# A hybrid decoder trunk whose front-stage products run in f32 instead of as pairs of f16 halves

**Profile.** How to read it: one execution, slowest core, us unless ns; L and a number is a source line. 1 busy time by engine, 2 the same in 40 slices (tenths; PEclk the granted TensorE clock), 3 DMA queues, 4 the chain that set the end, 5 groups by cost and what they waited for, 6 DMA issues and landing times.

```text
span 1621.9 us, 22749 instructions
## 1 busy us (share of the span) xinstructions
PE 1480.3 (91%) x9186; PEld 820.4 (51%) x9186; DVE 551.9 (34%) x714; ACT 515.6 (32%) x608; POOL 2.3 (0%) x7
## 2 busy tenths in 40 slices
PE   5999999979999989889779999999799999898895
PEld 4678678844334423323266785887443343333331
DVE  5639655651110111011165486456401110110102
ACT  6558767430001000000074586774300001000000
POOL 0000000000000000000000000000000000000000
PEclk9999999989999999999979999999899999999998
DMA  9635642887999999999937156348699999999994
GB/s 305 216 105 181 224 144 96 324 308 324 427 428 427 426 428 428 429 426 427 405 117 260 67 203 222 133 163 321 222 414 427 428 425 428 428 428 427 428 428 193
DMA packets 88048, 512.52 MB, mean 316 GB/s; under 512 B 13136, under 2 KB 13264, under 8 KB 63104
## 3 DMA queue, kind: packets, MB, share of 16 engines
q1 hardware_dynamic: 87360, 508.88, 77.8%
q10 hardware_dynamic: 576, 2.10, 0.3%
HBM read 509.92 MB, written 1.05 MB: 315 GB/s over the span
## 4 chain that ended last, share of the span: by engine, by line
PE 69%; DMA 19%; DVE 4%; issue 4%; ACT 3%; SPq 1%; DVEq 0%; ACTq 0%
PE bank L915 28%; PE bank L623 18%; DMA ring<-in_w_e_gate 10%; PE bank L639 9%; DMA area<-in_w_e_gate 5%; DMA ring<-in_w_e_down 4%; PE bank L902 3%; PE bank L594 3%; PE bank L876 3%; PE bank L790 2%; PE bank L819 1%; DVE ring L441 1%; PE bank L721 1%; ACT ring L994 0%; DMA ring<-in_w_in 0%
## 5 line engine op out<-in xcount | busy, mean ns | idle before, releaser
L915 PE MATMUL bank<-ring,area 128*64 128x512 f32 x1952 | 434.4, 597 | 38.6 <-DMA ring<-in_w_e_down 16.9
L623 PE MATMUL bank<-xT,ring 128*128 128x256 f16 x2688 | 304.4, 275 | 10.0 <-ACT xacc L1088 3.1
L915 PEld LDWEIGHTS bank<-ring,area 128*64 128x64 f32 x1952 | 137.7, 137 | 312.4 <-issue 256.2
L623 PEld LDWEIGHTS bank<-xT,ring 128*128 128x128 f16 x2688 | 261.7, 99 | 52.0 <-issue 5.1
L441 DVE SCALAR_TENSOR_TENSOR ring<-ring 128x4096 f16<-128x4096 f32 x48 | 212.3, 4423 | 86.0 <-ACT ring L994 85.8
L994 ACT ACTIVATE ring<-ring 128x4096 f16<-128x4096 f32 x48 | 173.4, 3613 | 24.2 <-PE bank L623 20.4
L1614 DVE TENSOR_TENSOR area<-bank,area 128x512 f32<-128x512 f32 x32 | 22.1, 692 | 464.6 <-PE bank L915 464.6
L915 PE MATMUL bank<-area 128*64 128x512 f32 x736 | 165.2, 595 | 15.0 <-DMA area<-in_w_e_down 5.0
L1600 DVE TENSOR_TENSOR x_nat<-x_nat,bank 128x512 f32<-128x512 f32 x64 | 41.4, 683 | 263.3 <-PE bank L902 263.3
L915 PEld LDWEIGHTS bank<-area 128*64 128x64 f32 x736 | 52.3, 137 | 118.3 <-issue 96.2
L1171 ACT ACTIVATE area<-bank 128x512 f32<-128x512 f32 x32 | 19.1, 597 | 272.2 <-PE bank L594 272.2
(11 more groups left out here) (181 smaller groups left out, 986.3 us busy)
## 6 DMA issues: line engine op xcount, KB each, us to landing
ring<-in_w_e_down SPq DMA_DIRECT2D x42, 2048.0 KB, 32.5
ring<-in_w_e_gate SPq DMA_DIRECT2D x40, 2048.0 KB, 33.2
ring<-in_w_e_up SPq DMA_DIRECT2D x40, 2048.0 KB, 32.2
ring<-in_w_in SPq DMA_DIRECT2D x38, 2048.0 KB, 7.9
area<-in_w_e_gate SPq DMA_DIRECT2D x18, 2048.0 KB, 31.4
area<-in_w_e_up SPq DMA_DIRECT2D x14, 2048.0 KB, 24.9
area<-in_w_e_down SPq DMA_DIRECT2D x14, 2048.0 KB, 36.5
spare<-in_w_e_up SPq DMA_DIRECT2D x10, 2048.0 KB, 38.0
```

Source lines behind the costliest of these rows:

```text
L623: mm = pe.matmul(bank[:, b, half * TOK:(half + 1) * TOK], w[:, wi, k, col:col + P], rhs[:, k, xi, :], start=(k == 0 and n == 0), stop=(k = ...
L915: mm = pe.matmul(bank[n * SLOTS:(n + 1) * SLOTS, b, :], lhs(k), weights(c, kk)[:, n * 512:(n + 1) * 512], start=(k == 0), stop=(k == KT - 1))
```

**Timings so far.**

| what | before |
| --- | --- |
| median of 3 runs | 1624.96 us (1624.31 to 1625.05) |
| the profiled execution | 1623.71 us, span 1621.9 us |
| TensorE matmul busy | 1480.3 us (91% of the span) |
| TensorE weight load busy | 820.4 us (51%) |
| VectorE busy | 551.9 us (34%) |
| ScalarE busy | 515.6 us (32%) |
| HBM read | 509.92 MB, 315 GB/s over the span |
| mean granted TensorE clock | 0.979 |

**Computes.**

```python
def reference(x, ...):            # x (1, 256, 1024) f32, DEPTH = 2 layers
    for i in range(DEPTH):
        h = x @ w_in[i]           # 1024 x 9744: the GLA and dilated-attention projections and gates
        q_g, k_g, v_g, r_g, a_g, q_d, k_d, v_d, gate_in = jnp.split(h, SPLIT_POINTS, axis=-1)
        log_a = log_sigmoid(a_g @ w_alpha_up[i] + b_alpha[i]) / GLA_TAU
        o = gla_chunked(q_g, k_g, v_g, log_a)
        o = o * rsqrt(mean(square(o)) + RMS_EPS) * gla_norm[i]
        y_gla = (o * silu(r_g)) @ w_gla_o[i]
        y_att = dilated_branch(q_d, k_d, v_d, positions) @ w_att_o[i]
        g_gla, g_att = jnp.split(sigmoid(gate_in), 2, axis=-1)
        mix = (g_gla * y_gla + g_att * y_att) @ w_out[i]
        x = layer_norm(DN_ALPHA * x + mix, ln1_g[i], ln1_b[i])
        y_moe = grouped_moe(x, w_router, b_router, w_e_gate[i], w_e_up[i], w_e_down[i])   # 16 experts, top 2
        x = layer_norm(DN_ALPHA * x + y_moe, ln2_g[i], ln2_b[i])
    return x
```

**Change tried.** Every product of the front stage becomes one f32 matmul of the weights as they land, with x, the probabilities, the values and the mix kept in f32. The halves and the steps that write them (`high`, `low`, `x_low`, `probabilities_low`, `mix_low`) go. All six ring places take front chunks, and TensorE waits for the landing itself. The raw q and k tiles of the attention rotate over three PSUM banks instead of two. The order of the places in the expert stage changes, and the copies of the probabilities and of x are divided between ScalarE and VectorE. Cut to its core:

```diff
-STAGES = 3
+STAGES = 6
...
-RING = ["spare", "area0", "area1", "r0", "r1", "r2", "r3", "r4", "r5"]
+RING = ["spare", "area0", "r0", "r1", "area1", "r2", "r3", "r4", "r5"]
 NORM_AT = 40
 FETCHED_FIRST = list(range(1, len(RING) + 1)) + [0, len(RING) + 1]
 PLACE = ["early"] + RING + ["late"]
 while len(PLACE) < PASS_CHUNKS:
     PLACE.append(RING[(len(PLACE) - 2) % len(RING)])
-PLACE[-1] = "r2"
+PLACE[-2:] = ["area1", "r3"]
...
+RAW_BANKS = (0, 1, 3)
...
-PRODUCTS = ((0, 0), (0, 1), (1, 0))
...
-        ring = sb("ring", [P, 2 * STAGES, CW])
+        ring = sb("ring", [P, STAGES, CW])
         x_nat = sb("x_nat", [P, TT, DM])
         xacc = sb("xacc", [P, TT, DM])
-        xT = sb("xT", [P, KT, 2, TOK], F16)
+        x32 = sb("x32", [P, KT, TOK])
...
-        w_a16 = sb("w_a16", [P, 2, KT, RANK], F16)
...
-        v_d = part(6144, 3072).bitcast(F16).rearrange("p (t i c) -> p t i c", t=TT, i=2)
+        v_d = part(6144, 3072, "p (t c) -> p t c", t=TT)
...
-        def low(dve, before, c):
-
-            dve.wait_ge(hi_done, before + (c + 1))
-            w = parts(c)
-            nc.vector.scalar_tensor_tensor(out=w[:, 1, :, :], in0=staged(c), scalar=W_SCALE,
-                                           in1=w[:, 0, :, :], op0=ALU.mult, op1=ALU.subtract).then_inc(split_done, 1)
...
-                    sp.wait_ge(split_done, before + (c + 1))
+                    else:
+                        sp.wait_ge(chunk_done, before + (c - STAGES + 1))
...
-                    elif int(name[1]) < STAGES:
-                        sp.wait_ge(split_done, before + (FRONT_CHUNKS - STAGES + int(name[1]) + 1 + STAGES))
                     else:
-                        sp.wait_ge(chunk_done, before + (FRONT_CHUNKS - 2 * STAGES + int(name[1]) + 1 + STAGES))
+                        sp.wait_ge(chunk_done, before + (FRONT_CHUNKS - STAGES + int(name[1]) + 1))
...
                 def arrived(c):
 
-                    pe.wait_ge(split_done, before + (c + 1 + STAGES))
+                    pe.wait_ge(landed[c % STAGES], front_loads + (c // STAGES + 1) * 16)
 
                 def bank_free(name):
 
                     user = BEFORE[name]
-                    if user.startswith(("vd", "at")):
-                        pe.wait_ge(dve_done, D(user))
-                    elif user.startswith("pt"):
-                        pe.wait_ge(dve_done, D(user[:-1], int(user[-1]) + 1))
-                    else:
+                    if user.startswith("pt"):
+                        if name == "at0":
+                            pe.wait_ge(act_done, A(user[:-1]))
+                        elif name.startswith("pt") and user[-1] == "1":
+                            pe.wait_ge(dve_done, D(user[:-1]))
+                    elif not name.startswith("pt"):
                         pe.wait_ge(act_done, A({"a": "aT", "ks0": "ksn0", "ks1": "ksn1"}.get(user, user)))
...
                 def features(b, half, w, col, rhs, kt=KT):
 
                     for k in range(kt):
-                        for n, (wi, xi) in enumerate(PRODUCTS):
-                            mm = pe.matmul(bank[:, b, half * TOK:(half + 1) * TOK], w[:, wi, k, col:col + P],
-                                           rhs[:, k, xi, :], start=(k == 0 and n == 0),
-                                           stop=(k == kt - 1 and n == 2))
+                        mm = pe.matmul(bank[:, b, half * TOK:(half + 1) * TOK], w[:, k, col:col + P],
+                                       rhs[:, k, :], start=(k == 0), stop=(k == kt - 1))
                     return mm
...
                     for k in range(KT):
                         if ready and k % 2 == 0:
                             pe.wait_ge(dve_done, D(ready[k // 2]))
-                        for n, (wi, xi) in enumerate(PRODUCTS):
-                            mm = pe.matmul(bank[:, b, :], lhs[:, k, xi, t * P:(t + 1) * P], w[:, wi, k, :],
-                                           start=(k == 0 and n == 0), stop=(k == KT - 1 and n == 2))
+                        mm = pe.matmul(bank[:, b, :], lhs[:, k, t * P:(t + 1) * P], w[:, k, :],
+                                       start=(k == 0), stop=(k == KT - 1))
...
+                pe.wait_ge(small_ready, layer + 1)
                 for k in range(KT):
-                    for n, (wi, xi) in enumerate(PRODUCTS):
-                        mm = pe.matmul(bank[0:RANK, 2, 0:TOK], w_a16[:, wi, k, :], xT[:, k, xi, :],
-                                       start=(k == 0 and n == 0), stop=(k == KT - 1 and n == 2))
+                    mm = pe.matmul(bank[0:RANK, 2, 0:TOK], w_a[:, k, :], x32[:, k, :],
+                                   start=(k == 0), stop=(k == KT - 1))
...
-                    if i >= 2:
-                        pe.wait_ge(act_done, A(f"raw{i - 2}"))
-                    ended(f"raw{i}", two_tiles(i % 2, parts(6 + i // 2), i % 2, xT))
+                    if i >= 3:
+                        pe.wait_ge(act_done, A(f"raw{i - 3}"))
+                    ended(f"raw{i}", two_tiles(RAW_BANKS[i % 3], staged(6 + i // 2), i % 2, x32))
...
-                            for n, (vi, pi) in enumerate(PRODUCTS):
-                                mm = pe.matmul(bank[:, 3, h * HD:(h + 1) * HD], probT[:, u % 2, s, pi, :],
-                                               v_d[:, kt, vi, g * 512 + h * HD:g * 512 + (h + 1) * HD],
-                                               start=(s == 0 and n == 0), stop=(s == len(tiles) - 1 and n == 2))
+                            mm = pe.matmul(bank[:, 3, h * HD:(h + 1) * HD], probT[:, u % 2, s, :],
+                                           v_d[:, kt, g * 512 + h * HD:g * 512 + (h + 1) * HD],
+                                           start=(s == 0), stop=(s == len(tiles) - 1))
...
-                merged = [f"mix{j}" for j in range(4)]
+                    ended(f"ya{j}", two_tiles(4 + j, staged(21, 1024), j, attT, 4))
+
+                merged = [f"ya{j}" for j in range(4)]
                 for t in range(TT):
                     for c in range(2):
                         if t == 0:
                             arrived(22 + c)
-                        ended(f"mo{c}{t}", tokens(4 + 2 * c + t, t, parts(22 + c), mix16, merged))
+                        ended(f"mo{c}{t}", tokens(4 + 2 * c + t, t, staged(22 + c), mixT, merged))
...
-                def high(c):
-
-                    if c < STAGES:
-                        act.wait_ge(weights_used, place_left(passes, f"r{STAGES + c}"))
-                    act.wait_ge(landed[c % STAGES], front_loads + (c // STAGES + 1) * 16)
-                    act.wait_ge(chunk_done, before + (c + 1))
-                    act.activation(parts(c)[:, 0, :, :], staged(c), ACT.Copy, scale=W_SCALE).then_inc(hi_done, 1)
 
                 def quads(b):
                     return bank[:, b, :].rearrange("p (k t) -> p k t", k=4)
 
-                def x_high(step):
-                    for t in range(TT):
-                        for c in range(2):
-                            act.wait_ge(*Pn(f"{step}{t}{c}"))
-                            act.activation(xT[:, 4 * c:4 * c + 4, 0, t * P:(t + 1) * P], quads(4 * c + t), ACT.Copy,
-                                           scale=X_SCALE).then_inc(act_done, 1)
-
-                x_high("xT")
-                high(0)
+                for t in range(TT):
+                    act.wait_ge(*Pn(f"xT{t}0"))
+                    act.activation(x32[:, 0:4, t * P:(t + 1) * P], quads(t), ACT.Copy).then_inc(act_done, 1)
...
-                        for j in range(UNITS[u][0] + 1):
-                            act.wait_ge(*Pn(f"pt{u}{j}"))
-                            if j == 0 and u >= 2:
-                                act.wait_ge(*Pn(f"pv{u - 2}"))
-                            act.activation(probT[:, u % 2, 3 * j:3 * j + 3, 0, :], quads(BANK[f"pt{u}{j}"])[:, 0:3, :],
-                                           ACT.Copy, scale=X_SCALE).then_inc(act_done, 1)
+                        act.wait_ge(*Pn(f"pv{u - 2}" if u >= 2 else f"pt{u}0"))
+                        act.activation(probT[:, u % 2, 0:3, :], quads(BANK[f"pt{u}0"])[:, 0:3, :], ACT.Copy)\
+                            .then_inc(act_done, 1)
...
-                def low_part(out, src, scale):
-
-                    hi, lo = out
-                    V.scalar_tensor_tensor(out=lo, in0=src, scalar=scale, in1=hi, op0=ALU.mult, op1=ALU.subtract)\
-                        .then_inc(dve_done, 1)
-
-                def x_low(step):
-                    for t in range(TT):
-                        for c in range(2):
-                            dve.wait_ge(act_done, A(f"{step}{t}{c}"))
-                            xv = xT[:, 4 * c:4 * c + 4, :, t * P:(t + 1) * P]
-                            low_part((xv[:, :, 0, :], xv[:, :, 1, :]), quads(4 * c + t), X_SCALE)
-
-
-                dve.wait_ge(small_ready, layer + 1)
-                V.tensor_scalar(w_a16[:, 0, :, :], w_a[:, :, :], W_SCALE, None, ALU.mult).then_inc(dve_done, 1)
-                own("wa", 1)
```

(149 more changed lines are left out.)

54 lines of the change are left out of this document (13 added, 41 removed).

**Predicted.** The prediction took TensorE to bound the front stage of each layer; 156 us for chunks plus 5 us for f32 probabilities less 30 us given back made +131 us, so 1755 us, range 1728 to 1785.

**Outcome.** Run time went up by 9.9%.

The changed kernel takes 1784.76 us (median of 4 runs, 1783.57 to 1785.98) against 1624.63 us before (median of 4): ratio 1.0987, 95% interval 1.0970 to 1.1003, 160 us slower. The span of the profiled execution went from 1621.9 to 1783.8 us. Beside the experiments the kernel before took 1624.46 us (median of 9), and their ratios are to that.

What follows compares the result with a forecast made beforehand.

Steps and rivals of the forecast that it cites:

- the forecast's +131 us: Whole kernel: 156 us for the chunks plus 5 us for f32 probabilities, less 30 us given back.
- TensorE bounds the front stage: Front stage of each layer: TensorE is the limit, busy 38.74 of 40 us, with the DMA share at 0.48.
- A chunk goes from 10.9 or 10.4 us to 14.1 or 13.8 us, +156 us: Front chunks: per layer 17 feature chunks gain 3.2 us and 7 token chunks 3.4 us each, +156 us in all.
- The alternative: Front chunks: f32 at 0.223 us per 512 columns, 7.1 us a chunk, kernel about 1,425 us; any faster result had 0.02.
- The expert stage stays as it is: Expert stage: it streams weights, and chunks loaded ahead get more time, so its length was expected not to change.
- 5 us for the f32 probabilities: Front stage, product with the f32 probabilities: 5 us added to the kernel's time.
- 30 us given back: Savings set against the added time: 8 us before layer 0's first chunk, 10 us at entries, 12 us of idle time.
- 8 ahead of the first chunk: Layer 0 before its first chunk: ScalarE's 3.62 us and VectorE's 4.44 us saved, 8 us.
- 10 at the entry of layer 1 and at the mix: A shorter entry of layer 1 and of the mix saves 10 us, an estimate.
- 12 of TensorE's idle time: Two front stages of some 300 us: part of TensorE's idle time, about 1 us in 40, saved, 12 us.
- A shorter entry of layer 1: Entry of layer 1: it becomes shorter, estimated at 10 us together with the entry of the mix.

**Why the direction and the chunks were right and the smaller terms wrong.**

The forecast was slower, 1755 us (1728 to 1785); measured were 1784.76 us. That this lies inside the range, by 0.24 us, is luck: two of the four runs lie above it (1785.54 and 1785.98 us), and the forecast's +131 us stands against 160 us. The main cause of the 160 us is the number of passes through TensorE: an f32 product costs as much as four f16 ones, and the kernel had used three. The 48 front chunks grew from 515.7 to 676.4 us of TensorE time. Two runs show it from both sides: with a fourth f16 matmul for each product added to the kernel before, and nothing else, the time is 1780.47 us; with three bf16 matmuls of the upper halves for each product of a chunk in the changed kernel, and nothing else, it is 1643.33 us.

- *TensorE bounds the front stage, and the copies on VectorE and ScalarE lie beside it.* Right. 247 us of VectorE's and 186 us of ScalarE's work went, and TensorE's idle time in the two front stages fell by 13.5 us only (32.5 to 19.0 us). Even that is mostly not the copies' doing: with the fourth f16 matmul and all copies in place it fell to 21.4 us, as longer matmuls alone cover more of the waits. So the work taken off within the front stages was hidden but for 2.4 us.

- *A chunk goes from 10.9 or 10.4 us to 14.1 or 13.8 us, +156 us.* Right, within 5 us: +160.7 us. It came from one small full-width f32 group, 1.79 us for 16 records of 128 columns, taken in proportion to columns; the large groups then showed (398.7 + 84.5)/2176 = 0.222 us for 256 columns and 193.2/448 = 0.431 us for 512. The alternative, that full-width f32 keeps the 0.223 us per 512 columns of the expert matmuls, was refuted by these 0.431 us. Those matmuls run two side by side: in the trace the two half-width records of a pair start 0.011 us apart and the next pair 0.429 us later, as long as one full-width record takes (27.47/64). The Trainium skill, "FP8 and Floating Point Precision", section "TensorE Precision Notes", says that true FP32 takes four passes, the low-by-low one included; by that, the trace agrees, at 676.4 us for f32 against 679.4 us for four f16 matmuls.

- *The expert stage stays as it is.* Right: 450.4 and 460.3 us before, 450.2 and 460.0 us after.

- *5 us for the f32 probabilities.* Wrong; this term was 18.0 us in the groups, and with this product alone put back to three f16 matmuls the kernel took 1768.37 us, 16.4 us less. The step that failed is the pricing by columns. These matmuls move 64 columns only, against 128 columns of weights. In f32 a record takes 0.115 us, in f16 0.034 us, more than three times as much, where 256 columns give about two (0.222 against 0.113 us). The f32 transposes beside them, with 128 moving columns and as many weights, take 0.11 us a record too (1.75 us for 16), so a shorter moving side bought nothing. The profile's records of the weight loads last 190 to 192 ns in f32 and 97 to 98 ns in f16: the weight load is the likeliest floor, though no run varied it alone. The Trainium skill, "TensorE: Matmul & The Clock Gate", section "LDWEIGHTS (loading the stationary operand)", puts a weight load at its columns divided by 1.2, in ns, and the section "Weight-path perf modes — Fast Weight Load (FWL) and DoubleRow" gives the faster load to full 128-column weights of any type but FP32. An estimate by that page is 107 ns for each f32 record; the trace agrees, with 0.103 us (0.62 us for 6) to 0.115 us, and with 0.034 us in f16.

- *30 us given back: 8 ahead of the first chunk, 10 at the entry of layer 1 and at the mix, 12 of TensorE's idle time.* Wrong as a sum; it was about 15 us: 13.5 of idle time, the mix's share included, and 4.4 at the start, less 3.1 at the entry of layer 1. The 12 us for the idle time fit, but mostly by the longer matmuls, as said. The two splitting steps ahead of the first chunk, 3.62 and 4.44 us, were taken whole. In the trace before, TensorE was at transposes and small products until about 26.7 us and then waited 1.9 us for the second of these steps, up to the first chunk at 28.55 us (waited for: us in total, times, longest):

```profile
PE bank L623 <- DVE ring L441: 1.9, 1, 1.9
```

So only 1.9 us of the 8 could be had from it; the other 2.5 us came because TensorE's own path became shorter, its rank-16 product 3.64 instead of 4.3 us for one. The step that failed was to remove a wait without asking which path comes second.

- *A shorter entry of layer 1.* Wrong in sign: 21.4 us became 24.5 us. VectorE was idle for 6.05 instead of 3.19 us before its first work of the layer, because six chunk loads instead of three had been asked for and the DMA still moved 387 GB/s when it came round the loop. With at most three chunks asked for ahead, the idle time was back at 3.19 us and the entry at 21.4 us. The rank-16 product also ran in this stretch, after 5.57 us without work on TensorE and at a granted clock of 0.50 to 0.57 (0.50 is its 1.2 GHz level). Its f32 form took 6.42 us there, against 4.75 us of f16 in the kernel before, and 3.64 us in layer 0 at a clock of 1.00. VectorE's shorter preparation ahead of it (1.6 instead of 3.1 us) made up for that.

The misses of 5 us on the chunks, 13 on the probabilities and 15 on what is given back all point the same way, and together they are about the 30 us by which the time lies above the forecast.

**What to carry to other kernels.**

Where TensorE is the limit, count passes first: three f16 matmuls were a quarter cheaper than one f32 product (515.7 against 676.4 us in the chunks), and the engines that make the halves cost little as long as they stay hidden, here 2.4 us of TensorE's idle time and 4.3 us at the start, with four passes on both sides. Don't price an f32 matmul by its moving columns alone when these are few: with 128 columns of weights, 64 moving columns took as long as 128, while from 128 to 512 the time went by columns (0.11, 0.22 and 0.43 us). When a step is taken off a path, name the path that ends second: the idle time that the trace put to that step (1.9 us) was a better guide here than the length of the steps (8 us). And look what deeper prefetching puts on the DMA queues at a loop's return.

**What the runs showed of the hardware that was not expected.**

- VectorE's idle time at the loop's return depends on the DMA traffic: 3.19 us at 3 GB/s, 6.05 us at 387 GB/s. With six and with three chunks ahead the queue that carries instructions moves two packets from 893 to 901 us, so a late fetch of code is the likely reason; which packet VectorE waited for isn't shown. The Trainium skill, "Runtime: NRT & Kernel Launch", section "Instruction fetch mechanics", says that a taken branch to a page not held has to wait for a fetch by DMA; that this is what happens here is not shown. The queues of the changed kernel in this stretch (packets, MB, share of the 16 DMA engines' time):

```profile
q1 hardware_dynamic: 1525, 3.07, 104.6%
q14 instruction: 2, 0.02, 0.5%
```

- Reading every second 16-bit element for both operands made a bf16 matmul only about 3% slower than contiguous f16: 0.116 against 0.113 us for 256 columns and 0.225 against 0.218 us for 512, over all chunks. As far as time goes, the upper halves of f32 data can be used where they lie.
- With 256 and 512 moving columns, four f16 matmuls and one f32 matmul take the same time within 0.5% (679.4 against 676.4 us over 48 chunks).
